# Gate and up weights fetched as whole 8 KB rows of two experts, in place of 4 KB half rows of four

## The chip, the cores and the metric

The kernel runs on one core of one Trainium2 chip. The metric is device time in microseconds (us) of one execution, taken as the median of three runs. The profile is of one further execution, whose own time is given beside its span.

## The reference, cut to what matters

Two layers run over 256 tokens of width 1024, all in float32. Each layer has a mixer (layer 0: a short convolution beside an attention with low-rank keys; layer 1: a chunkwise retention) and then a mixture of experts. The change touches the experts' weights alone. There are 32 experts to a layer, in 4 groups of 8, and each token uses two of them:

```python
N_EXPERTS, TOP_K, D_EXPERT = 32, 2, 256          # D_MODEL = 1024

def hier_moe(h, rg_w, rg_b, re_w, re_b, w_gate, w_up, w_down):
    ...
    def expert_step(acc, params):
        wg, wu, wd, cw = params                  # (1024, 256), (1024, 256), (256, 1024)
        y = (jax.nn.silu(hf @ wg) * (hf @ wu)) @ wd
        return acc + cw[:, None] * y.astype(jnp.float32), None
    ...
```

The three weights of an expert are 1 MB each, so a layer's experts are 96 MB (of 2^20 bytes), and every one of them is read.

## The kernel before, in words

**Slots and quads.** The routing gives each expert 32 slots for tokens. Four experts make a quad (`quad`, line 1095), which fills the 128 rows of TensorE's output; a layer has 8 quads. For each quad TensorE runs, in program order: the gate product (line 1110, u = 0), the scatter of the quad before it (line 1085), the up product (line 1110, u = 1), the gather of the next quad's tokens (line 1075), four transposes (lines 1134 and 1136), and the down product (line 1145). In the last quad line 1123 adds the residual between the scatter and the up product, and a scatter follows each half of the down product. A float32 matmul shows as two instructions in the trace, so one gate or up product is 64 instructions.

**Chunks.** Weights arrive in chunks of 2 MB, six to a quad (`CHUNKS`): r = 0 and 1 are gate, 2 and 3 are up, 4 and 5 are down; n counts the chunks of a layer, 48 in all. Partition p of a gate or up weight holds 8 rows of the matrix, which are 2048 floats (8 KB) that lie next to each other in memory. A chunk of before takes half of them, 1024 floats (4 KB), from all four experts of the quad: chunk 0 has the first half of the contraction (k = 0 to 3) and chunk 1 the second (k = 4 to 7). So the first 32 instructions of a product need the first chunk alone, and the last 32 the second. Down rows are 4 KB, and 2 KB in a layer's last quad, where the two down chunks are the two halves of the columns.

**Places.** Nine places in SBUF are used in turn (`PLACES`, `PLACE_ORDER`). Six are one run of 16 KB to a partition and take a chunk in one DMA; two (`MIXED`) are two runs of 8 KB and take two DMAs; one (`SPLIT_PLACE`) is a run of 12 KB and one of 4 KB and takes two (`load_three`, `load_fourth`). `pieces` counts a chunk's DMAs, from which `chunk` works out what to wait for.

**Order of the loads.** All of them are issued by SP, in program order (`load_chunk`, `load_run`, line 570). Before chunk n from the tenth on SP waits for the semaphore `chunk_used`, which TensorE raises once for each chunk that it is done with, so chunk n goes out when chunk n - 9 is released. In layer 0 the first three chunks go out in pieces of one expert between the last loads of the mixer's weights (`load_piece`, line 554). In layer 1 the first nine go out before the experts start, during the end of the retention. `use_chunk` (line 1090) is TensorE's wait for a landing.

**Who else waits.** ScalarE's silu waits for `chunk_used` to reach 6q + 4 (line 799), which is the end of the up product. Behind a layer's last chunk SP goes on to the next stage's loads.

The lines of the product, of before:

```python
for u in range(2):
    for half in range(2):
        ...
        w = use_chunk(l, CHUNKS * i + 2 * u + half)
        for kk in range(KD // 2):
            k = KD // 2 * half + kk
            for e in range(PER_QUAD):
                ins = pe.matmul(..., w[e][:, FE * kk:FE * (kk + 1)], ...)
        ins.then_inc(chunk_used, 1)
```

Of the kernel before, what the change touches and what calls it, by code (L numbers as in the profile page):

```python
# [29 lines left out]
D = 1024  # L30
SEQ = 256
TT = SEQ // P
KD = D // P
# [37 lines left out]
FE = 256  # L71
KF = FE // P
SLOTS = 32
# [3 lines left out]
CHUNKS = 6  # L77
PLACES = 9
SPLIT_PLACE = 8
LAYER_CHUNKS = CHUNKS * QUADS  # L80
PIECED = 3
PLACE_ORDER = ((3, 4, 0, 1, 7, 5, 8, 6, 2), (3, 4, 5, 7, 6, 8, 0, 1, 2))
# [81 lines left out]
def build(nc, a, out):  # L164
    ctx = ExitStack()
    with ctx:
# [190 lines left out]
        chunk_used = sem("chunk_used")  # L357
# [99 lines left out]
        def pieces(l, n):  # L457

            if l == 0 and n < PIECED:
                return PER_QUAD  # L460
            return 2 if PLACE_ORDER[l][n % PLACES] in (SPLIT_PLACE,) + MIXED else 1

        def chunk(l, n):

            ring = n % PLACES
            loads = sum(pieces(layer, m) for layer in range(l + 1)
                        for m in range(ring, LAYER_CHUNKS if layer < l else n + 1, PLACES))
            return places[PLACE_ORDER[l][ring]], chunk_ld[ring], 16 * loads
# [7 lines left out]
        xselT = M[:, 0:1024].rearrange("p (k s) -> p k s", k=KD)  # L476
# [6 lines left out]
        r = M[:, 4608:5120]  # L483
# [30 lines left out]
        wg_d = a["moe_w_gate"].rearrange("l e (p k) f -> (l e) p (k f)", k=KD)  # L514
        wu_d = a["moe_w_up"].rearrange("l e (p k) f -> (l e) p (k f)", k=KD)
# [14 lines left out]
        def _(sp):  # L530
# [18 lines left out]
            def load_piece(n, e):  # L549

                assert n < PIECED
                dst, ld, _ = chunk(0, n)
                src = (wg_d, wu_d)[n // 2][e, :, D * (n % 2):D * (n % 2 + 1)]
                sp.dma_start(dst[e], src).then_inc(ld, 16)

            def chunk_src(l, n):
                i, r = n // CHUNKS, n % CHUNKS
                four = slice(EXPERTS * l + PER_QUAD * i, EXPERTS * l + PER_QUAD * (i + 1))
                if r < 4:
                    return (wg_d, wu_d)[r // 2][four, :, D * (r % 2):D * (r % 2 + 1)]  # L560
                if i < QUADS - 1:
                    return wd_k[r - 4][four]
                rows = slice(KF * four.start, KF * four.stop)
                return wd_d[rows, :, HALF * (r - 4):HALF * (r - 3)]

            def load_run(at, l, n, e, count):

                ld, src = chunk(l, n)[1], chunk_src(l, n)
                rows = src.shape[0] // PER_QUAD
                sp.dma_start(at.rearrange("p (e n) -> p e n", e=rows * count),  # L570
                             src[rows * e:rows * (e + count)].rearrange("e p n -> p e n")).then_inc(ld, 16)
# [424 lines left out]
        def _(pe):  # L996
# [93 lines left out]
            def use_chunk(l, n):  # L1090

                at, ld, loaded = chunk(l, n)
                pe.wait_ge(ld, loaded)
                return at

            def quad(l, i):
                q = QUADS * l + i
                b = q % 2

                if q:  # L1100
                    pe.wait_ge(act_ready, q)
                for u in range(2):
                    for half in range(2):
                        if u == 0:
                            pe.wait_ge(gath_sb, 2 * q + half + 1)
                        w = use_chunk(l, CHUNKS * i + 2 * u + half)
                        for kk in range(KD // 2):
                            k = KD // 2 * half + kk
                            for e in range(PER_QUAD):
                                ins = pe.matmul(PS[SLOTS * e:SLOTS * (e + 1), GU, FE * u:FE * (u + 1)],  # L1110
                                                xselT[:, k, SLOTS * e:SLOTS * (e + 1)], w[e][:, FE * kk:FE * (kk + 1)],
                                                start=(k == 0), stop=(k == KD - 1))
                        ins.then_inc(chunk_used, 1)
                    if u == 0 and i:
                        if i == 1:
                            pe.wait_ge(third_ready, (8, 12)[l])
                        for h in range(2):
                            scatter(q - 1, 1 - b, h)
                    if u == 0 and i == QUADS - 1:
                        for c in range(4):  # L1120
                            h, t = c // 2, c % 2
                            pe.wait_ge(x_full, 4 * l + t + 1)
                            pe.matmul(PS[:, Z[c], :], ident, x[:, t, HALF * h:HALF * (h + 1)], start=False, stop=False)
                if i + 1 < QUADS:
                    gather(q + 1, 1 - b)
                if i == 0:
                    pe.wait_ge(route_ready, l + 1)

                pe.wait_ge(act_ready, q + 1)
                pe.wait_ge(weighted, q + 1)  # L1130
                if i:
                    pe.wait_ge(turn_sb, q)
                for k in range(KF):
                    pe.transpose(PS[:, TURN, P * k:P * (k + 1)], act_sb[:, P * k:P * (k + 1)], ident)
                for t in range(TT):
                    ins = pe.transpose(PS[:, TURN, 2 * P + P * t:2 * P + P * (t + 1)],  # L1136
                                       sel_w[b][:, t].rearrange("p e s -> p (e s)"), ident)
                ins.then_inc(turn_ps, 1)

                pe.wait_ge(turn_sb, q + 1)  # L1140
                if i + 1 < QUADS:
                    pe.wait_ge(gath_sb, 2 * (q + 2))
                def down(w, k, h, at):
                    for e in range(PER_QUAD):
                        ins = pe.matmul(PS[SLOTS * e:SLOTS * (e + 1), DOWN[h], :],  # L1145
                                        turn[b][:, P * k + SLOTS * e:P * k + SLOTS * (e + 1)],
                                        w[e][:, HALF * at:HALF * (at + 1)], start=(k == 0), stop=(k == KF - 1))
                    return ins

                if i < QUADS - 1:  # L1150
                    for k in range(KF):
                        w = use_chunk(l, CHUNKS * i + 4 + k)
                        ins = down(w, k, 0, 0)
                        if k == KF - 1:
                            ins.then_inc(down_ps, 1)
                        down(w, k, 1, 1).then_inc(chunk_used, 1)
                else:
                    for h in range(2):
                        w = use_chunk(l, CHUNKS * i + 4 + h)
                        down(w, 0, h, 0)  # L1160
                        down(w, 1, h, 1).then_inc(chunk_used, 1)
                        scatter(q, b, h)
# [34 lines left out]
            n = 4 * SUBLAYERS  # L1197
# [9 lines left out]
            for t in range(TT):  # L1207
                for k in range(KD):
                    ins = pe.matmul(PS[:, t, 0:LOWRANK], hT[:, k, P * t:P * (t + 1)], w_low[:, k, :],
                                    start=(k == 0), stop=(k == KD - 1))  # L1210
# [18 lines left out]
            for k in range(3):  # L1229
                for t in range(TT):  # L1230
                    at = 256 * (k % 2) + P * t
                    ins = pe.transpose(PS[:, k // 2, at:at + P], low[:, t, P * k:P * (k + 1)], ident)
# [6 lines left out]
            for t in range(TT):  # L1239
                for h in range(2):  # L1240
                    for k in range(2):
                        ins = pe.matmul(PS[:, 2 * t + h, 0:4 * QK], lowT[:, k, P * t:P * (t + 1)], w_uq[:, k, 4 * QK * h:4 * QK * (h + 1)],
                                        start=(k == 0), stop=(k == 1))
# [11 lines left out]
            for u, src in enumerate((q_sb, k_sb)):  # L1255
                pe.wait_ge(qk_ready, u + 1)
                for h in range(HEADS):
                    for t in range(TT):
                        at = 256 * (h % 2) + P * t
                        ins = pe.transpose(PS[0:QK, 4 * u + h // 2, at:at + P], src[:, t, h, :], ident)  # L1260
# [17 lines left out]
            for h in range(HEADS):  # L1278
# [11 lines left out]
                for j in range(3):  # L1290
                    ins = pe.transpose(PS[:, 2 + b, P * j:P * (j + 1)], prob[:, b, P * j:P * (j + 1)], ident)
# [14 lines left out]
            for k in range(4):  # L1306
                for t in range(TT):
                    at = 256 * (k % 2) + P * t
                    ins = pe.transpose(PS[:, 6 + k // 2, at:at + P], o_sb[:, t, P * k:P * (k + 1)], ident)
# [5 lines left out]
            for t in range(TT):  # L1315
                for h in range(2):
                    for k in range(KD):
                        if k == 4 and t + h == 0:
                            pe.wait_ge(oT_ready, 1)
                        ins = pe.matmul(PS[:, 2 * t + h, :], yT0[:, k, P * t:P * (t + 1)],  # L1320
                                        w_out0[k][:, HALF * h:HALF * (h + 1)], start=(k == 0), stop=(k == KD - 1))
# [47 lines left out]
            for part in range(2):  # L1369
                raw, ld, loaded = part_raw(part)  # L1370
# [4 lines left out]
                for t in range(TT):  # L1375
                    for k in range(4):
                        kk = 4 * part + k
                        ins = pe.matmul(PS[:, t, :], hT[:, kk, P * t:P * (t + 1)], raw[:, k, :], start=(kk == 0), stop=(kk == KD - 1))
# [5 lines left out]
            for c in range(1, RET_CHUNKS):  # L1384
                for i in range(4):
# [5 lines left out]
                    for t in range(TT):  # L1391
                        n = 2 * c + t
                        if n >= 4 and i == 0:
                            pe.wait_ge(ret_sb, n - 3)
                        for k in range(2):
                            kk = 2 * i + k
# [712 lines left out]
```

## Time and profile before

| | |
|---|---|
| median of three runs | 883.08 us (880.29 to 883.97) |
| the profiled execution | 882.97 us, span 881.1 us |
| TensorE's mean granted clock | 0.943 |
| TensorE busy | 770.1 us, 87% of the span |
| VectorE, ScalarE, GpSimd busy | 379.7, 208.2, 113.0 us |
| read from memory | 305.89 MB, of which the gate and up weights are 134 MB |
| layer 0's experts on TensorE | from 173.4 to 402.7 us |
| layer 1's experts on TensorE | from 647.9 to 871.1 us |

Times in the rows are counted from the start of the span; what lies around the span is 1.9 us. A busy TensorE isn't one at its peak, since the ends of its matmuls are modelled. PEclk of 1.00 is 2.4 GHz, and 0.50 is 1.2 GHz. The DMA share is the mean busy share of the core's 16 DMA engines and can come out a little over 1, because packets overlap; GB/s is what they moved.

### The profile page before, as it was taken

Reading aid. Unit: us, or ns where it says so; the run is one execution under the profiler, and the core shown is the slowest. Engines: PE = TensorE matmul, PEld = TensorE weight load, DVE = VectorE, ACT = ScalarE, POOL = GpSimd, SP = SyncE. Lnnn points to the kernel's source line nnn. Section 1 sums busy time; section 2 is a strip of 40 time slices with the busy share of each in tenths; the row PEclk is TensorE's granted clock in tenths of the full one; section 3 lists DMA queues with packets and bytes.
Section 4 is the critical chain, followed back from the end, with each engine's and each line's share of the span. In section 5 each row is a group of like instructions: output and inputs, shape, how many; then the busy total and the mean of one; then the engine's idle time right before and its main releaser. Section 6 shows DMA issues by size and latency. Waiting matters only on the chain.

```text
span 881.1 us, 11981 instructions
## 1 busy us (share of the span) xinstructions
PE 770.1 (87%) x5016; PEld 517.6 (59%) x5016; DVE 379.7 (43%) x711; ACT 208.2 (24%) x413; POOL 113.0 (13%) x53
## 2 busy tenths in 40 slices
PE   4798989799988888787989899989879999888874
PEld 1476864476645553533767788868666666635531
DVE  0576976720111101107789868996831111101004
ACT  0126530130101100102315335554221111101100
POOL 1000430010000000403297300000020000000210
PEclk9899999999998998989999999989989999988996
DMA  9999699999999999995875768689659999999993
GB/s 352 394 388 352 221 332 395 410 408 409 409 409 409 409 409 409 409 393 182 315 247 200 262 237 325 248 345 409 269 221 410 409 409 409 409 409 410 409 399 123
DMA packets 94546, 307.75 MB, mean 349 GB/s; under 512 B 9061, under 2 KB 10118, under 8 KB 94362
## 3 DMA queue, kind: packets, MB, share of 16 engines
q1 hardware_dynamic: 92248, 306.71, 90.1%
q8 instruction: 41, 0.67, 0.3%
q10 hardware_dynamic: 2242, 0.25, 0.2%
q14 instruction: 15, 0.12, 0.0%
HBM read 305.89 MB, written 1.05 MB: 348 GB/s over the span
## 4 chain that ended last, share of the span: by engine, by line
PE 49%; DMA 27%; DVE 7%; SPq 6%; POOL 6%; ACT 3%; issue 2%; DVEq 0%; ACTq 0%; POOLq 0%
DMA W<-in_moe_w_up 11%; PE PS L1110 8%; PE PS L1075 7%; DMA W<-in_moe_w_gate 6%; SPq L570 5%; PE PS L1085 4%; PE PS L1145 4%; PE PS L1217 3%; PE PS L1400 2%; PE PS L1398 2%; PE PS L1399 2%; DMA M<-in_moe_w_gate 2%; PE PS L1445 2%; PE PS L1447 2%; PE PS L1446 2%
## 5 line engine op out<-in xcount | busy, mean ns | idle before, releaser
L1075 PEld LDWEIGHTS PS<-M,x 128*128 128x128 f32 x512 | 123.2, 335 | 7.4 <-issue 5.8
L1075 PE MATMUL PS<-M,x 128*128 128x128 f32 x512 | 126.2, 407 | 1.4 <-DVE M L1686 1.4
L1110 PE MATMUL PS<-W,M 128*32 128x256 f32 x1456 | 100.9, 392 | 14.6 <-DMA W<-in_moe_w_gate 8.4
L1712 DVE TENSOR_TENSOR M<-M,PS 128x256 f32<-128x256 f32 x16 | 6.7, 421 | 217.9 <-ACT M L800 217.9
L1110 PEld LDWEIGHTS PS<-W,M 128*32 128x32 f32 x1456 | 53.9, 112 | 57.5 <-issue 25.5
L1478 DVE TENSOR_TENSOR w_lo<-W,w_hi 128x1024 fp32r<-128x1024 f32 x50 | 77.4, 1585 | 9.0 <-ACT w_hi L922 9.0
L1398 PE MATMUL PS<-w_hi,h_hi 128*128 128x512 f32 x176 | 70.9, 403 | 4.7 <-DVE w_lo L1478 4.6
L792 ACT ACTIVATE M<-PS,mod_c 128x128 f32<-128x128 f32 x128 | 48.2, 457 | 102.3 <-PE PS L1075 102.3
L800 ACT ACTIVATE M<-PS 128x256 f32<-128x256 f32 x16 | 6.1, 384 | 273.0 <-PE PS L1110 273.0
L922 ACT ACTIVATE w_hi<-W 128x1024 fp32r<-128x1024 f32 x50 | 51.6, 1058 | 78.5 <-PE PS L1400 41.1
L1399 PE MATMUL PS<-w_lo,h_hi 128*128 128x512 f32 x176 | 69.3, 394 | 0.0
L1085 PE MATMUL PS<-M 128*128 128x512 f32 x128 | 66.4, 662 | 3.2 <-DVE M L1706 3.2
L1400 PE MATMUL PS<-w_hi,h_lo 128*128 128x512 f32 x176 | 69.1, 393 | 0.0
L2060 POOL TENSOR_TENSOR x<-x,ln_g 128x1024 f32<-128x1024 f32 x6 | 15.2, 2526 | 396.7 <-PE PS L1075 359.7
L1145 PE MATMUL PS<-W,M 128*32 128x512 f32 x328 | 56.8, 740 | 8.8 <-DVE M L1714 8.8
L1110 PE MATMUL PS<-M 128*32 128x256 f32 x536 | 51.1, 407 | 12.1 <-DMA M<-in_moe_w_gate 7.4
L1714 DVE COPY M<-PS 128x512 f32<-128x512 f32 x16 | 11.1, 692 | 104.8 <-PE PS L1136 104.8
L1085 PEld LDWEIGHTS PS<-M 128*128 128x128 f32 x128 | 25.5, 213 | 42.1 <-issue 33.6
L1706 DVE TENSOR_TENSOR M<-PS,gates 128x512 f32<-128x512 f32 x32 | 22.1, 692 | 60.0 <-PE PS L1145 60.0
L1217 PE MATMUL PS<-hT,W 128*128 128x256 f32 x192 | 44.5, 379 | 0.0
L1110 PEld LDWEIGHTS PS<-M 128*32 128x32 f32 x536 | 26.2, 115 | 29.3 <-issue 17.5
L1145 PE MATMUL PS<-M 128*32 128x512 f32 x172 | 34.5, 722 | 9.7 <-DVE M L1714 9.7
(293 smaller groups left out, 1098.7 us busy)
## 6 DMA issues: line engine op xcount, KB each, us to landing
W<-in_moe_w_up SPq DMA_DIRECT2D x18, 2048.0 KB, 21.2
W<-in_moe_w_gate SPq DMA_DIRECT2D x18, 2048.0 KB, 22.0
W<-in_moe_w_down SPq DMA_DIRECT2D x17, 2048.0 KB, 23.6
W<-in_ret_w_in SPq DMA_DIRECT2D x24, 1024.0 KB, 6.4
M<-in_ada_mix_w SPq DMA_DIRECT2D x27, 512.0 KB, 8.1
M<-in_ada_ffn_w SPq DMA_DIRECT2D x24, 512.0 KB, 6.3
W<-in_ada_ffn_w SPq DMA_DIRECT2D x24, 512.0 KB, 5.2
W<-in_ada_mix_w SPq DMA_DIRECT2D x20, 512.0 KB, 9.0
```

Source lines behind the costliest of these rows:

```text
L570: sp.dma_start(at.rearrange("p (e n) -> p e n", e=rows * count), src[rows * e:rows * (e + count)].rearrange("e p n -> p e n")).then_inc(ld ...
L792: ins = act.activation(xselT[:, k, :], PS[:, GATH[k // 4], P * (k % 4):P * (k % 4) + P], ACT.Identity, bias=mod_c[:, 2 * l + 1, 0, k:k + 1 ...
L922: act.activation(w_hi[q % 4][:, :], raw, ACT.Copy).then_inc(w_hi_ready, 1)
L1075: ins = pe.matmul(o, xk[:, t, k, :], sel[b][:, t].rearrange("p e s -> p (e s)"), start=(t == 0), stop=(t == TT - 1))
L1085: ins = pe.matmul(PS[:, Z[2 * h + t], :], turn[b][:, 2 * P + P * t:2 * P + P * (t + 1)], y_sb[:, HALF * h:HALF * (h + 1)], start=(q % QUAD ...
L1110: ins = pe.matmul(PS[SLOTS * e:SLOTS * (e + 1), GU, FE * u:FE * (u + 1)], xselT[:, k, SLOTS * e:SLOTS * (e + 1)], w[e][:, FE * kk:FE * (kk ...
L1145: ins = pe.matmul(PS[SLOTS * e:SLOTS * (e + 1), DOWN[h], :], turn[b][:, P * k + SLOTS * e:P * k + SLOTS * (e + 1)], w[e][:, HALF * at:HALF ...
L1217: ins = pe.matmul(PS[:, bank, 256 * half:256 * half + 256], w_conv[j][:, k, P * c:P * (c + 1)], hT[:, k, :], start=(k == 0), stop=(k == KD ...
L1398: pe.matmul(PS[:, n % 4, :], h_hi[:, tok], hi[:, k, :], start=(kk == 0), stop=False)
L1399: pe.matmul(PS[:, n % 4, :], h_hi[:, tok], lo[:, k, :], start=False, stop=False)
L1400: ins = pe.matmul(PS[:, n % 4, :], h_lo[:, tok], hi[:, k, :], start=False, stop=(kk == KD - 1))
L1478: eng.tensor_tensor(w_lo[q % 4][:, :], half_raw(q)[0], w_hi[q % 4][:, :].bitcast(F32), ALU.subtract)\
```

## The change

A gate or up chunk holds whole rows of two experts: chunk r = 0 or 2 has experts 0 and 1 of the quad, chunk r = 1 or 3 has experts 2 and 3. Size, place and order of the chunks stay. A DMA whose run holds whole experts copies 8 KB rows. The split place can't hold its second pair of experts in one run, so it takes three DMAs there (8 KB rows of one expert, 4 KB rows of half an expert, 4 KB rows of the other half). The three chunks of layer 0 that go out in pieces still go out in pieces of 4 KB rows. TensorE waits for both chunks of a product ahead of its first matmul, and releases the first at the second expert's last matmul and the second at the fourth expert's. The matmuls and their order stay.

```diff
@@ pieces
             if l == 0 and n < PIECED:
                 return PER_QUAD
+            if PLACE_ORDER[l][n % PLACES] == SPLIT_PLACE and n % CHUNKS < 4:
+                return 3
             return 2 if PLACE_ORDER[l][n % PLACES] in (SPLIT_PLACE,) + MIXED else 1
@@ load_piece
-                src = (wg_d, wu_d)[n // 2][e, :, D * (n % 2):D * (n % 2 + 1)]
+                src = (wg_d, wu_d)[n // 2][2 * (n % 2) + e // 2, :, D * (e % 2):D * (e % 2 + 1)]
@@ chunk_src
                 if r < 4:
-                    return (wg_d, wu_d)[r // 2][four, :, D * (r % 2):D * (r % 2 + 1)]
+                    return (wg_d, wu_d)[r // 2][four.start + 2 * (r % 2):four.start + 2 * (r % 2 + 1)]
@@ load_run
                 ld, src = chunk(l, n)[1], chunk_src(l, n)
+                if n % CHUNKS < 4:
+                    if e % 2 == 0 and count % 2 == 0:
+                        sp.dma_start(at.rearrange("p (e n) -> p e n", e=count // 2),
+                                     src[e // 2:(e + count) // 2].rearrange("e p n -> p e n")).then_inc(ld, 16)
+                        return
+                    for j in range(0, count, 2):
+                        width = D * min(2, count - j)
+                        sp.dma_start(at[:, D * j:D * j + width],
+                                     src[(e + j) // 2, :, D * (e % 2):D * (e % 2) + width]).then_inc(ld, 16)
+                    return
@@ quad
                 for u in range(2):
+                    w = use_chunk(l, CHUNKS * i + 2 * u) + use_chunk(l, CHUNKS * i + 2 * u + 1)
                     for half in range(2):
                         if u == 0:
                             pe.wait_ge(gath_sb, 2 * q + half + 1)
-                        w = use_chunk(l, CHUNKS * i + 2 * u + half)
                         for kk in range(KD // 2):
                             k = KD // 2 * half + kk
                             for e in range(PER_QUAD):
                                 ins = pe.matmul(PS[SLOTS * e:SLOTS * (e + 1), GU, FE * u:FE * (u + 1)],
-                                                xselT[:, k, SLOTS * e:SLOTS * (e + 1)], w[e][:, FE * kk:FE * (kk + 1)],
+                                                xselT[:, k, SLOTS * e:SLOTS * (e + 1)], w[2 * e + half][:, FE * kk:FE * (kk + 1)],
                                                 start=(k == 0), stop=(k == KD - 1))
-                        ins.then_inc(chunk_used, 1)
+                                if k == KD - 1 and e % 2:
+                                    ins.then_inc(chunk_used, 1)
```

## Rows read from the trace of the kernel before

**Rows 1.** The page: DMA share and GB/s in 40 equal slices.

```profile
DMA  9999699999999999995875768689659999999993
GB/s 352 394 388 352 221 332 395 410 408 409 409 409 409 409 409 409 409 393 182 315 247 200 262 237 325 248 345 409 269 221 410 409 409 409 409 409 410 409 399 123
```

**Rows 2.** Busy time by stretch, 4 KB rows streaming; last columns: clock, DMA share, GB/s.

```profile
160.00:375.00 215.00, 188.28 (x1564) 120.40 (x1563) 36.84 (x115) 31.71 (x79) 14.92 (x6) 0.93 1.03 409
660.00:842.00 182.00, 161.44 (x1380) 104.07 (x1371) 22.85 (x52) 23.80 (x63) 9.41 (x4) 0.95 1.02 409
```

**Rows 3.** The timeline of TensorE, up products of quads that wait for landings.

```profile
291.81 1.93 PE L1110 MATMUL PS<-W,M 128*32 128x256 f32 x32 [1.06 <-DMA W<-in_moe_w_up]
...
353.38 1.93 PE L1110 MATMUL PS<-W,M 128*32 128x256 f32 x32 [1.06 <-DMA W<-in_moe_w_up]
```

**Rows 4.** The chain that ended last, layer 0: one quad paced by TensorE.

```profile
208.55 3.59 PE PS L1110 x64
212.14 7.82 PE PS L1075 x32
...
221.60 3.64 PE PS L1145 x32
...
232.32 3.64 PE PS L1110 x64
```

**Rows 5.** The chain that ended last, from the last gate landing of layer 0.

```profile
375.28 3.47 PE PS L1110 x32
378.75 3.63 PE PS L1085 x8
382.38 3.43 PE PS L1123 x8
385.81 3.64 PE PS L1110 x64
```

**Rows 6.** The timeline of TensorE, last gate product of layer 1, its two halves.

```profile
837.10 1.93 PE L1110 MATMUL PS<-W,M 128*32 128x256 f32 x32 [0.42 <-DMA W<-in_moe_w_gate]
842.18 3.24 PE L1110 MATMUL PS<-W,M 128*32 128x256 f32 x32 [3.15 <-DMA W<-in_moe_w_gate]
```

**Rows 7.** Busy time by stretch, the last gate half of each layer.

```profile
375.20:378.80 3.60, 3.52 (x33) 1.71 (x34) 0.00 (x0) 0.00 (x0) 0.00 (x0) 0.55 1.04 414
842.10:845.50 3.40, 3.32 (x33) 1.79 (x33) 0.00 (x0) 0.00 (x0) 0.00 (x0) 0.58 1.03 410
```

**Rows 8.** Busy time by stretch, 2 KB rows streaming.

```profile
851.00:859.00 8.00, 6.25 (x77) 3.07 (x79) 1.11 (x2) 1.67 (x2) 0.00 (x0) 1.00 1.05 387
392.00:400.00 8.00, 7.04 (x36) 1.53 (x28) 2.19 (x4) 0.00 (x0) 0.00 (x0) 0.79 1.06 384
```

**Rows 9.** The DMA view of 409 to 410 us, inside a lone load of 8 KB rows.

```profile
DMA packets 55, 0.45 MB, mean 451 GB/s; under 512 B 0, under 2 KB 0, under 8 KB 0
...
q1 hardware_dynamic: 55, 0.45, 106.2%
```

**Rows 10.** SP's timeline at the start of layer 1's experts.

```profile
634.08 0.48 SPq L570 DMA_DIRECT2D M<-in_moe_w_up  x1
657.75 0.37 SPq L570 DMA_DIRECT2D W<-in_moe_w_up  x1
659.48 2.09 SPq L570 DMA_DIRECT2D W<-in_moe_w_down  x2
662.93 0.37 SPq L570 DMA_DIRECT2D M<-in_moe_w_gate  x1
...
674.31 0.37 SPq L570 DMA_DIRECT2D M<-in_moe_w_gate  x1
```

**Rows 11.** The chain that ended last, first gate and up product of layer 1.

```profile
655.83 7.04 PE PS L1110 x128
```

**Rows 12.** Busy time by stretch, ahead of SP's first issue in layer 1's experts.

```profile
650.00:658.00 8.00, 8.00 (x69) 6.98 (x72) 0.00 (x0) 3.62 (x9) 4.73 (x2) 0.91 0.01 3
```

## The prediction

> **What bounds the kernel now.** I read the page's 40 slices first. From slice 8 to slice 17 and from slice 31 to slice 38 the DMA engines are full and move 408 to 410 GB/s without a dip [rows 1]; these are the experts of the two layers. The busy time by stretch says the same: 409 GB/s at a DMA share of 1.02 to 1.03, over 215 us and over 182 us [rows 2]. In a stretch that streams without a gap, time is bytes over rate, whatever TensorE does beside it. Next I asked the timeline whether TensorE keeps up. In the later quads it stands still until an up chunk has landed, at 291.81 and again, two quads on, at 353.38 [rows 3]: 61.57 us, or 30.8 us for a quad. Six chunks of 2 MB at 409 GB/s are 30.8 us as well. A quad that TensorE paces itself takes 23.8 us, from 208.55 to 232.32 [rows 4]. So TensorE has 7 us to spare in a quad, and the loads set the pace.
>
> The ends of each layer differ. From the landing of the last quad's second gate chunk (375.28 in layer 0) the chain runs on TensorE alone: the second half of the gate product, a scatter, the residual, and an up product whose chunks are there [rows 5]. Layer 1 has the same chain from 842.18 [rows 6]. What a faster stream gives is thus counted up to these two landings.
>
> **The change part by part.** *Longer rows, gain.* Each of the 16 DMA engines moves one row after another. At 409 GB/s a 4 KB row costs 16 x 4096 / 409 = 160.2 ns [rows 2]. Where 2 KB rows stream, the rate is 387 and 384 GB/s, 85.0 ns a row at their mean [rows 8]. The second 2 KB of a row thus cost 75.2 ns, and 85.0 - 75.2 = 9.8 ns are a fixed cost per row. An 8 KB row in place of two of 4 KB saves it once: 310.6 ns in place of 320.4. The trace has one load of 8 KB rows, the retention's decay table. In its middle 55 packets, all of 8 KB or more, kept 16 engines 106.2% busy for 1 us, 309 ns each [rows 9]; against 320.4 that is 11.4 ns. A row of 8 KB therefore does move as one packet. It is a lone load, so I take 9.8 from the full streams, and keep 11.4 as the upper end; the lower end is no gain at all, a rival below.
>
> The Trainium skill (DMA: Bandwidth & Descriptors, "Why small descriptors are slow (HBM only)") puts the fixed cost of a packet at some 3 cycles, which at the page's 850 MHz I estimate at 3.5 ns; by it the whole change would come to 885.5 us. The rows of this case show a larger cost (9.8 ns), and I go by them.
>
> How many rows? In layer 0 all stretches from the fourth chunk on (issued at about 151 us) lie in the full stream. Gate and up chunks from there to the landing that counts are 27, or 54 MB; five of them sit in the split place, where half stays in 4 KB rows, which leaves 49 MB, 6272 rows of 8 KB, 392 to an engine. 392 x 9.8 ns = **3.8 us**. In layer 1 the stream is full from the tenth chunk on; that makes 23 gate and up chunks, 46 MB, less 2 MB for the split place: 352 rows an engine, **3.4 us**. The chunks behind the two landings hold nobody up: the last up chunks land two chunks (9.9 us) after, and TensorE comes to them 10.5 us after [rows 5], later still with the change.
>
> *The wait for both chunks, in the middle.* TensorE now idles while the first chunk of a pair lies there, and has 64 instructions to do after the second lands instead of 32. I cost this at nothing in the middle quads: the 7 us to spare cover it. After an up pair has landed, TensorE has 3.6 us of up product, 7.8 of gather, 1.6 of transposes and the wait for their copy, and 3.6 of down product [rows 4], 16.7 us; the next gate pair lands 20.1 us after (four chunks). If that cover goes, the third rival holds.
>
> *The same wait at the two ends, loss.* Behind the last gate landing the chain now has 64 instructions, not 32. The 32 took 3.47 and 3.24 us because the clock there was granted at 0.55 and 0.58, mostly the 1.2 GHz level, after TensorE had stood still for 3 us; the half ahead of it, at 2.4 GHz, took 1.93 with its tail [rows 6, 7], and 128 in a row took 7.04, or 1.76 for 32 [rows 11]. If the clock comes back as late as now, the added 32 run at 2.4 GHz and cost **1.8 us** in each layer. Bounds: 0, if all 64 run at 2.4 GHz (3.6 [rows 5] against 3.47), and 3.5, if all 64 run at 1.2 GHz (7.0). I take the middle one: the pause ahead of the landing is 20.1 - 16.7 = 3.4 us, much as it is now.
>
> *The later release, loss at one place.* The first chunk of a pair is now released with the second. Behind that release SP waits, in order, with every later load. In the stream this is hidden by the four chunks (20 us) that SP has queued ahead. At the start of layer 1's experts it isn't: all nine places are full, the DMA engines are idle from 650 to 658 us [rows 12], and SP's first issue comes at 657.75, when the first 32 of the 128 instructions from 655.83 are done [rows 10, 11]. Now it comes after some 60 of them: 655.83 + 60/128 x 7.04 = 659.1, plus the same delay, 659.3. The queue starts **1.5 us** later, and all of layer 1's stream with it. Behind it the second issue (659.48) hardly moves, and the pause in SP's issues until 674.31 is covered, as four chunks keep the engines busy to about 680.
>
> *The small edits.* Seven chunks in the split place take three DMAs instead of two. SP issues a DMA in 0.37 us when its queue has room [rows 10], behind 20 us of queued loads: nothing. The three early chunks in pieces keep count, size and row length: nothing. The matmuls, ScalarE's and VectorE's work and GpSimd's queue stay; silu still waits for the fourth release, at the end of the up product.
>
> **The sum.** -3.8 + 1.8 in layer 0, which moves all that follows by 2.0 us; +1.5 - 3.4 + 1.8 = -0.1 in layer 1. Together -2.1 us from the profiled execution's 882.97, which is 0.1 below the median shown: **880.9 us**. About 0.5%, or 4.4 us, is what a measurement of this kernel can tell from no change, so this is within it. With the terms at their bounds the case spans 876.0 (11.4 ns, no cost at the ends) to 884.3 (both ends at 3.5).
>
> **The rivals.** *First: the ends cost nothing.* The full gate product might meet a clock that is at 2.4 GHz, as TensorE's pauses shift by several microseconds. The price is the 3.6 us of the two ends, and the time 877.3. For it: an up half after a wait of 1.06 us took 1.93 us, the high level [rows 3]. Against: both last gates met the low level after 3 us [rows 6, 7], and the wait won't be short.
>
> *Second, slower: long rows stream no faster.* Something else than the row might set 409 GB/s. Then only the waits remain: +1.5 + 3.6 = 5.1 us, or 888.1. It decides from a saving below 5.1 us / 744 rows = 6.9 ns a row: under that the kernel gets slower. For it: the 309 ns are from a lone load, and the rate of 2 KB rows was read in short stretches at the layers' ends. Against: the DMA share is over 1 with 2 KB and with 4 KB rows [rows 2, 8], so the engines and not the memory are what is full, and the two estimates agree.
>
> The Trainium skill (DMA: Bandwidth & Descriptors, "SWDGE vs HWDGE vs iDMA") says of the transfers that GpSimd issues that a packet is best kept to 4096 B, which, if it held for SP's, would split the long rows and give this rival. The trace disagrees for SP's queue, with 55 packets out of 55 at 8 KB [rows 9].
>
> *Third, slower: TensorE becomes the bound.* It will wait longer, and so might run more at 1.2 GHz. A quad of 23.8 us with its gate and up products (7.2 us) wholly at that level takes 31.0, over the 30.1 of the faster stream. Over the nine or so quads that wait for landings this adds 8 us, and 3.4 more at the ends: 892. It decides once over 6.3 us of a quad's TensorE work run at half speed. Against: the halves now run at the high level after their waits [rows 3].
>
> **How the numbers follow.** Forecast 0.64, first rival 0.18, second 0.11, third 0.07. The range 876.8 to 885.2 holds the forecast with nearly all its bounds and the first rival, and leaves out the two slower ones, 0.18 in all. Faster by over 0.5% (under 878.7): most of the first rival and a sixth of the forecast, 0.25. Slower by over 0.5% (over 887.5): the third rival and half of the second, 0.13. The rest, 0.62, is within.
>
> **What would show it.** In the profile after, the rate in the middle of the experts should rise from 409 to some 417 GB/s, and the distance between the up products of waiting quads fall from 30.8 to 30.1 us. DMA packets should fall by about 14,700 (115 MB that now go as 8 KB rows). TensorE's waits at line 1110 should come ahead of runs of 64 and never of 32. The last gate should take 5.0 to 5.3 us, and SP's first issue in layer 1's experts should come 3.4 us after the gate product starts, not 1.9. A rate still at 409 makes the first step wrong; a quad paced by TensorE at over 30 us, the second; a last gate of 3.5 or 7 us, the third.

## The result and the profile after

The changed kernel takes **875.95 us** (median of 20 runs, 872.61 to 880.04). The kernel before, run beside it 20 times, takes 880.46 us (876.82 to 883.97). The ratio is 0.9948, 95% interval [0.9933, 0.9962]: 4.6 us faster. The change was timed three times more, beside the kernel before each time: 0.9953, 0.9938 and 0.9941. The mean of the four is 0.9945, or -4.8 us. The forecast was -2.1 us and 880.9.

The page of the changed kernel, the share and rate of the DMA engines in 40 slices and the count of packets:

```profile
DMA  9999699999999999995865668789658999999994
GB/s 352 393 389 359 220 322 391 412 418 416 414 417 419 414 414 419 416 385 168 321 243 201 244 212 320 277 338 404 260 248 353 415 420 413 416 418 418 415 408 163
DMA packets 79939, 307.75 MB, mean 351 GB/s; under 512 B 9174, under 2 KB 10231, under 8 KB 65035
```

Busy time by stretch after: the long streams of both layers, then the last gate product of each (PE, PEld, DVE, ACT, POOL with counts, then clock, DMA share, GB/s):

```profile
160.00:371.00 211.00, 176.78 (x1533) 119.19 (x1531) 36.85 (x115) 31.73 (x80) 14.13 (x6) 0.96 1.02 416
662.00:840.00 178.00, 152.32 (x1300) 101.73 (x1292) 22.85 (x52) 23.80 (x63) 8.38 (x4) 0.97 1.02 417
371.60:376.80 5.20, 5.10 (x65) 2.84 (x66) 0.00 (x0) 0.00 (x0) 0.16 (x1) 0.73 1.01 415
840.00:844.00 4.00, 3.85 (x65) 2.64 (x66) 0.00 (x0) 0.00 (x0) 1.02 (x1) 1.00 1.03 424
```

The streams run at 416 and 417 GB/s where they ran at 409 [rows 1, 2], and there are 14,607 packets fewer than the 94,546 of before. Both are what the forecast said (some 417, about 14,700).

TensorE's timeline after, two gate products that wait for landings, two quads apart:

```profile
280.59 2.10 PE L1123 MATMUL PS<-M 128*32 128x256 f32 x33 [3.55 <-DMA M<-in_moe_w_gate]
...
340.83 5.02 PE L1123 MATMUL PS<-W,M 128*32 128x256 f32 x64 [3.37 <-DMA W<-in_moe_w_gate]
```

From 280.59 to 340.83 are 60.24 us, 30.1 for a quad, as forecast (30.8 before [rows 3]). The second product took 5.02 us where one at full clock takes 3.66; in the middle the loads hide the wait for both chunks, as an experiment below shows on 4 KB rows.

The chain that ended last, from the last gate landing of each layer to the statistics behind it:

```profile
371.70 4.95 PE PS L1123 x64
376.65 3.63 PE PS L1098 x8
380.28 3.43 PE PS L1137 x8
383.72 3.66 PE PS L1123 x64
...
389.73 1.97 PE PS L1159 x16
...
399.14 0.71 DVE stats L1737
...
840.15 3.66 PE PS L1123 x64
...
856.90 1.97 PE PS L1159 x16
...
866.31 0.71 DVE stats L1737
```

The landing of layer 0 comes 3.6 us earlier than at 375.28 [rows 5]. Behind it stand 64 instructions in place of 32. They took 4.95 us in layer 0 (the clock granted at 0.73), close to the 5.0 to 5.3 of the forecast, and 3.66 in layer 1, at a clock of 1.00. In a second profile of the changed kernel they took 4.93 and 5.35, and in three later ones 3.66 and 3.66, 3.66 and 5.35, 5.35 and 5.35. So of ten last gates six met a granted clock of 0.68 to 0.73, and four one of 1.00. The chain of layer 0 in the first of the three later profiles:

```profile
370.48 3.66 PE PS L1123 x64
...
387.22 3.18 PE PS L1159 x16
```

SP's timeline after, at the start of layer 1's experts:

```profile
633.48 0.44 SPq L574 DMA_DIRECT2D M<-in_moe_w_up  x1
658.86 0.38 SPq L574 DMA_DIRECT2D W<-in_moe_w_up  x1
659.28 3.40 SPq L583 DMA_DIRECT2D W<-in_moe_w_down  x2
662.72 0.51 SPq L574 DMA_DIRECT2D M<-in_moe_w_gate  x1
```

The first gate product starts at 655.24, SP's first issue follows 3.62 us after; before it was 1.92 [rows 10, 11]. The later release thus costs 1.7 us there, where 1.5 was forecast. From this issue to the last gate landing the stream takes 181.29 us in place of 184.43, that is 3.1 us less, and 181.42 against 185.04 in a second pair of profiles, 3.6 less (forecast: 3.4).

### The profile page after: what moved, and what is told of

It reads as the page before. It is cut to its first block, busy times and chain, and to the rows that moved or that the text cites. A ratio compares the mean times of both kernels' runs of the same rounds, so it can differ in the third digit from the quotient of the medians.

```text
span 876.3 us, 12003 instructions
## 1 busy us (share of the span) xinstructions
PE 752.5 (86%) x5016; PEld 518.7 (59%) x5016; DVE 380.3 (43%) x711; ACT 207.8 (24%) x413; POOL 113.0 (13%) x53
## 4 chain that ended last, share of the span: by engine, by line
PE 40%; DMA 32%; DVE 11%; POOL 6%; SPq 5%; ACT 3%; issue 2%; DVEq 0%; POOLq 0%; ACTq 0%
DMA W<-in_moe_w_gate 13%; PE PS L1123 10%; DMA M<-in_moe_w_gate 7%; PE PS L1088 6%; PE PS L1098 3%; PE PS L1159 3%; PE PS L1231 3%; DMA W<-in_ada_ffn_w 3%; SPq L579 2%; PE PS L1459 2%; PE PS L1461 2%; PE PS L1460 2%; DMA W<-in_ada_mix_w 2%; PE PS L1223 2%; DMA M<-in_ada_mix_w 2%
## 5 line engine op out<-in xcount | busy, mean ns | idle before, releaser
L1123 PE MATMUL PS<-W,M 128*32 128x256 f32 x1456 | 112.0, 399 | 25.9 <-DMA W<-in_moe_w_gate 16.8
L1123 PEld LDWEIGHTS PS<-W,M 128*32 128x32 f32 x1456 | 64.1, 115 | 72.0 <-issue 48.1
L1123 PE MATMUL PS<-M 128*32 128x256 f32 x536 | 76.9, 398 | 13.9 <-DMA M<-in_moe_w_gate 11.3
L1098 PE MATMUL PS<-M 128*128 128x512 f32 x128 | 59.7, 607 | 3.3 <-DVE M L1720 3.3
L1123 PEld LDWEIGHTS PS<-M 128*32 128x32 f32 x536 | 39.0, 115 | 26.4 <-issue 20.4
L1159 PE MATMUL PS<-W,M 128*32 128x512 f32 x328 | 44.2, 595 | 8.8 <-DVE M L1728 8.8
L1098 PEld LDWEIGHTS PS<-M 128*128 128x128 f32 x128 | 22.8, 189 | 34.7 <-issue 27.8
L1412 PEld LDWEIGHTS PS<-w_hi,h_hi 128*128 128x128 f32 x176 | 33.9, 193 | 12.5 <-DVE w_lo L1492 5.2
```

What stands on the lines that cost most here:

```text
L1098: ins = pe.matmul(PS[:, Z[2 * h + t], :], turn[b][:, 2 * P + P * t:2 * P + P * (t + 1)], y_sb[:, HALF * h:HALF * (h + 1)], start=(q % QUAD ...
L1159: ins = pe.matmul(PS[SLOTS * e:SLOTS * (e + 1), DOWN[h], :], turn[b][:, P * k + SLOTS * e:P * k + SLOTS * (e + 1)], w[e][:, HALF * at:HALF ...
L1412: pe.matmul(PS[:, n % 4, :], h_hi[:, tok], hi[:, k, :], start=(kk == 0), stop=False)
```

## The experiments

**The waits without the rows.** The theory is the sum: rows -7.2, waits +5.1. Its rivals: TensorE's clock gives the waits back, or the rows bring more. This kernel is the one before with the waits and the releases of the change. Its rows stay at 4 KB. The kernel before and the changed one were profiled once more beside it.

```
+ pair = [use_chunk(l, CHUNKS * i + 2 * u + half) for half in range(2)]
  for half in range(2):
...
-     w = use_chunk(l, CHUNKS * i + 2 * u + half)
+     w = pair[half]
...
-     ins.then_inc(chunk_used, 1)
+         if k == KD - 1 and e % 2:
+             ins.then_inc(chunk_used, 1)
```

> The chunks of before (4 KB half rows of four experts), with the wait for both chunks and the later release. My prediction's terms: 1.5 us at the start of layer 1 and 1.8 at each end, 5.1 us slower than before, ratio 1.006; rate 409 GB/s. Theory A: the start costs 1.5 us, but the two ends together give back some 2.6 us (the chains behind the last landings at 2.4 GHz), so about 1 us faster than before, ratio 0.996 to 1.001.

> The kernel before, unchanged, for a second profile of the chains behind the last gate landings (from that landing to the first statistics of the sublayer's end: 27.4 us in layer 0 and 28.9 in layer 1 of the first profile). Theory A (the clock there is a trait of the kernel): again 27 to 29 us with the last gate half at 3.2 to 3.5 us. Theory B (the clock's fall lands by chance): one of the two is 25 to 26 us, with the gate half at 1.7 to 1.9.

> The changed kernel, unchanged, for a second profile. Theory A (waiting for pairs leaves the chain behind the last landing at 2.4 GHz): 26 to 27.5 us from the last gate landing to the first statistics in both layers, as in the first profile (27.4 and 26.2). Theory B (chance): one of them 28 us or more. The rate of the stream is 416 to 417 GB/s by either.

884.21 us, ratio 1.0042 [1.0022, 1.0061]: the waits alone cost 3.7 us [1.9, 5.4], and the rate in layer 0's stream stays at 409 GB/s. The whole interval is above nothing, and the forecast's 5.1 lies inside it. The second look at the kernel before took 883.02 us, at the changed one 876.60.

The chain of the kernel before in its second profile, at the down product of each layer:

```profile
376.51 3.36 PE PS L1110 x32
...
392.92 3.54 PE PS L1145 x16
...
860.39 3.39 PE PS L1145 x16
...
871.22 0.71 DVE stats L1723
```

Here the first 16 instructions of the down product took 3.54 and 3.39 us, and 3.43 and 2.83 in the first profile of this kernel; in the changed kernel they take 1.97 in nine of the ten cases of its five profiles (3.18 in the one shown above), and 1.97 also in the kernel with the waits alone. Both profiled executions of before stand 2.5 us over the median of its 20 runs, and these 16 instructions, 1.46 + 0.86 us and 1.57 + 1.42 us longer than 1.97, are about as much. That they are the whole of it is argued, not shown.

**The long rows without the waits at the ends of the stream.** The changed kernel, but the last gate pair of each layer and the first of layer 1 keep half rows of four experts, with a wait for each chunk.

```
+HALVED = ((1, 0, 0), (0, QUADS - 1, 0), (1, QUADS - 1, 0))
+        def whole(l, n):
+            return n % CHUNKS < 4 and (l, n // CHUNKS, n % CHUNKS // 2) not in HALVED
...
+                    both = whole(l, n)
+                    if both:
+                        w = use_chunk(l, n) + use_chunk(l, n + 1)
...
+                        if not both:
+                            w = use_chunk(l, n + half)
```

> The changed kernel, with the old half rows and the old waits for three gate products alone: the last quad's in each layer and the first quad's in layer 1. My prediction's terms: the start gives back 1.5 us and each end 1.8, less 0.3 for shorter rows in each last gate, so 4.5 us faster than the change, ratio to before 0.990. Theory A: the start gives back 1.5 us, the ends nothing or a loss of up to 2 us, as the last pair of pauses is split again: 0.993 to 0.996 of before.

872.46 us, 0.9901 [0.9873, 0.9929], or -8.7 us. This is nearly twice the gain of the change. Its chain shows what is late next, the landing of the last up pair:

```profile
359.94 22.51 DMA W<-in_moe_w_up
382.58 3.72 PE PS L1135 x64
...
388.66 1.97 PE PS L1174 x16
...
398.07 0.71 DVE stats L1752
...
821.23 21.91 DMA W<-in_moe_w_up
843.28 3.72 PE PS L1135 x64
```

**The clock at the last gate.** If the clock that TensorE meets behind the last landing sets the ends' price, useless matmuls in its wait should change the time. They compute nothing that is used. In the kernel before, seven stand ahead of the last gate's second half (3.2 us in the trace); in the changed one, nine ahead of the last gate pair (4.1 us). A third kernel has the last up pair in halves too, beside the three pairs above, and a fourth adds six matmuls ahead of its last gate halves (2.8 us).

```
+                    if u == 0 and i == QUADS - 1:
+                        for _ in range(9):
+                            pe.matmul(PS[:, TURN, 0:256], ident, cst[:, 0:256], start=True, stop=True)
```

> The kernel before, with seven extra matmuls of no use (3.0 us, the identity against constants into a PSUM bank that is free there) ahead of the wait for the second half of the last gate product in each layer. Theory A (the pause ahead of the landing puts the clock at 1.2 GHz, which the gate half and, once more, the down product pay for): the last gate half falls from 3.2 to 3.5 us to 1.8 to 2.0, the chains behind the landings from 27.4 to 28.9 us to 24.4 to 26, and the time by 3 to 5 us (ratio 0.994 to 0.997). Theory B (the clock there is chance): the chains stay at 27 to 29 us in at least one layer, and the ratio is within 0.998 to 1.002.

> The changed kernel, with nine such matmuls (3.9 us) ahead of the wait for the last gate pair in each layer. Theory A: the full gate product there takes 3.6 to 3.8 us in both layers, not 4.9 to 5.4, and the time falls by some 3 us against the change, ratio to before 0.990 to 0.992. Theory B: no change beyond chance, 0.994 to 0.996.

> The hybrid, with old half rows and old waits for the last quad's up product too. In the hybrid the chain waits for that product's second landing. If the wait for two chunks costs what the added 32 instructions take, this gives 1.7 us at each end less 0.3 for the shorter rows: 2.8 us faster than the hybrid, ratio to before 0.987. If the clock takes that back, 0.990.

> The same, with six extra matmuls (2.6 us) ahead of the second halves of the last gate products. Theory A: a further 0 to 3 us, where the gate half was still at 1.2 GHz: 0.984 to 0.987. Theory B: the same as without them.

With the filling the last gate took 3.66 and 3.59 us in the changed kernel, and its second half 1.93 in both layers in the kernel before; the pauses were filled and the gate product ran at the high clock. The times: 0.9988 [0.9967, 1.001] for before with it, 0.994 [0.9917, 0.9962] for the changed kernel with it, 0.9911 [0.9878, 0.9943] for the up pair in halves, 0.9918 [0.9891, 0.9945] with six matmuls. None of the three with filling differs measurably from its kernel without it, nor the up pair in halves from the version above. TensorE's timeline of the kernel before with its seven matmuls says why there:

```profile
371.22 3.29 PE L1108 MATMUL PS<-cst 128*128 128x256 f32 x14
374.44 1.93 PE L1113 MATMUL PS<-M 128*32 128x256 f32 x32
...
390.18 3.44 PE L1148 MATMUL PS<-W,M 128*32 128x512 f32 x16 [1.53 <-DMA W<-in_moe_w_down]
```

TensorE was early, and the down product waited 1.53 us for its own chunk (1.79 in layer 1). So in the kernel before the last down chunk stands close behind the chain, and a faster gate alone brings at most part of its microseconds. With the last up pair in halves the chain came to that landing too, with a wait of 1.44 us; it gained nothing on the version above. These runs do not price the clock alone, though. The gate half starts at 374.44 as soon as the filling ends, without a wait for its landing, and so do the last gates behind the nine and the six matmuls. The weights had landed before, and the filling may have held the gate up by part of what the clock gave back.

**One end at a time.** Of the halves above, either only layer 1's first gate, or only the two last gates; the changed kernel was timed on the same chip. The two last gates were timed on two more chips.

```
+HALVED = ((1, 0, 0),)
...
+HALVED = ((0, QUADS - 1, 0), (1, QUADS - 1, 0))
```

> The changed kernel with old half rows and the old wait for one product alone, the first gate of layer 1, whose chunks land before the stream begins. Prediction's term: 1.5 us faster than the change. By the profiles of the wait alone 1.9. Ratio to the change 0.998, and SP's first issue 1.9 us after that gate starts, not 3.6.

> The changed kernel with old half rows and old waits for the last gate of each layer alone. Prediction's terms: 1.8 us less at each end, and 0.3 us lost to shorter rows, 3.0 us faster than the change, ratio to it 0.9966. If the ends cost next to nothing, as the chains of four profiles say (27.4 and 27.0 us with the change, 27.4 and 28.1 before), the ratio is 0.999 to 1.001, and the hybrid's gain over the change is the start's alone.

> The changed kernel again, timed beside the two others on one chip, as their base. Ratio to before 0.993 to 0.9965.

> The changed kernel with old half rows and old waits for the last gate of each layer alone, a second time, beside the change on another chip. Ends of 1.8 us each: 3.0 us faster than the change. Ends of nothing: within 1 us of it. The first time gave 0.9908 against 0.9953 of before, 4.0 us.

> The changed kernel as their base, a further time. Ratio to before 0.9935 to 0.997.

> The changed kernel with old half rows and old waits for the last gates alone, on the same chip. By its two runs so far 3.4 to 4.0 us faster than the change; by the wait at the ends alone with short rows (1.5 us) it would be 0.9.

> The changed kernel as the base of both. Ratio to before 0.993 to 0.997.

The two last gates in halves: 0.9908, 0.9899 [0.9871, 0.9927] and 0.9923, beside the change's 0.9953, 0.9938 and 0.9941 on the same chips. The differences are -4.0, -3.4 and -1.6 us, in the mean **-3.0**, good to some 1.5. The forecast's prices give -3.6 for the ends and +0.6 for 64 rows of 8 KB an engine that are halves again, -3.0 as well. The first gate of layer 1 in halves: 0.9943 [0.9922, 0.9963], 0.9 us below the change on that chip, where 1.5 was priced; this is less than a measurement of this size can tell. SP's timeline of that kernel shows that the delay itself is gone; its first gate product starts at 650.26, and the issue follows after 1.93 us:

```profile
652.19 0.38 SPq L581 DMA_DIRECT2D W<-in_moe_w_up  x1
653.92 3.79 SPq L590 DMA_DIRECT2D W<-in_moe_w_down  x2
```

**The same split on the kernel before, 4 KB rows throughout:** the wait for both chunks only at the last gate of each layer, or everywhere but there and at layer 1's first gate.

```
+                    both = u == 0 and i == QUADS - 1
...
+                    both = not (u == 0 and i == QUADS - 1) and (l, i, u) != (1, 0, 0)
```

> The kernel before, with the wait for both chunks and the later release for the last gate product of each layer alone. If the ends cost what the prediction said (1.8 us each): 3.6 us slower than before, ratio 1.004. If the clock gives it back at the down product: 0.999 to 1.001, and the chains from the landing to the first statistics stay at 27 to 28 us.

> The kernel before, with the wait for both chunks everywhere but at these two places and at layer 1's first gate. Prediction: hidden, ratio 0.999 to 1.001. If the fewer and longer pauses leave the clock at 2.4 GHz behind them: up to 3 us faster, 0.9965 to 0.999, which the prediction lacked.

At the ends: 883.08 us, 1.0017 [0.9998, 1.0035], or +1.5 us [-0.2, 3.1]. In the middle: 0.9994 [0.9969, 1.002], nothing. The chain of the first one, from the last gate landing of both layers:

```profile
374.72 6.05 PE PS L1113 x64
...
844.00 5.23 PE PS L1113 x64
```

The 64 instructions took 6.05 and 5.23 us, against 3.47 and 3.24 for the 32 of before [rows 5, 6]. The product is 2.6 and 2.0 us longer, though the timing, with its +1.5, shows less than their sum. Up to the first statistics the chain takes 28.5 and 27.7 us, against 27.4 and 28.9 in the first profile of before, as the first 16 of the down product took 1.97 here in both layers.

**Does work behind the landing reach the end?** If the chain behind the last gate had room, the ends could cost nothing, as the first rival says. So the changed kernel got eight useless matmuls on that chain in each layer, behind the gate product.

```
+                    if u == 0 and i == QUADS - 1:
+                        for _ in range(8):
+                            pe.matmul(PS[:, TURN, 0:256], ident, cst[:, 0:256], start=True, stop=True)
```

> The changed kernel with eight extra matmuls of no use (3.4 us at 2.4 GHz) behind the last gate product of each layer, on the chain itself. If work behind the landing goes into the time in full: 6.8 us slower than the change, ratio to it 1.0078. If the chain has slack behind the gate (another landing, or a clock that comes back): 2 to 5 us, and the added work of the wait for both chunks, half as much, would cost 1 to 2.5 in all.

884.14 us, 1.0038 [1.0019, 1.0057], beside the change's 0.9941 on the same chip: 0.0097, or 8.5 us, with an uncertainty of some 2.5. Its chain:

```profile
370.99 5.35 PE PS L1123 x64
376.34 3.65 PE PS L1130 x16
379.99 3.43 PE PS L1098 x8
383.42 3.43 PE PS L1140 x8
...
840.54 6.30 PE PS L1123 x64
846.85 3.65 PE PS L1130 x16
850.50 3.43 PE PS L1098 x8
```

The added matmuls and the scatter behind them take 7.08 us (3.65 + 3.43) where the scatter alone took 3.63, so 3.4 us more in each layer and 6.9 in all. All of it came back in the time. There is no room behind that landing in the changed kernel, and added work there has its price.

## Why the prediction missed

**The direction and the mechanism held.** The rows stream faster at the rate that was forecast, a quad of 30.1 us hangs on the loads, the middle waits are hidden, and the ends and the start cost time. The second rival (no faster stream) falls by 416 GB/s; the third (TensorE becomes the bound) by the 30.1 us and by the middle waits' 0.9994. The first rival (the ends cost nothing) falls by the eight added matmuls, and by the -3.0 us of the last gates in halves; but the high clock that it counted on came at four of ten last gates.

**The base.** The sum was made against the profiled execution's 882.97, and the median of three runs, 883.08, seemed to bear it out. The median of 20 runs is 880.46. Of the 4.95 us between 880.9 and 875.95, 2.5 are this. The prediction's -2.1 on 880.46 would be 878.4. A profiled execution of this kernel can stand 2.5 us from the median, and three runs did not show it.

**The step that failed: "Longer rows, gain".** It was priced at -7.2 us, 744 rows an engine at 9.8 ns, and came out larger, by three routes. The change less the waits alone is -4.8 - 3.7 = -8.5 us, good to some 2. The version with three pairs in halves gains 8.7 us though 64 of these rows are at 4 KB again (the pair at the start of layer 1 is not among the 744); with 64 x 9.8 ns = 0.6 for them it is -9.3, good to some 2.5. The last gates in halves gain 7.9 us in the mean; with 0.6 for their rows and the start's 0.9 to 1.5, -9.4 to -10.0, good to some 2. So the timings put the rows at 8.5 to 10 us, 11.4 to 13.4 ns a row. The lone load's 11.4 ns, which the prediction kept as its upper end, was the nearer price. The forecast's -7.2 is inside the error of the first route and at the edge of the second's. The change brought 2.7 us more than the -2.1 of the forecast. By the first route 1.3 of them are rows and 1.4 are waits that were priced too dear; by the two others nearly all are rows.

The traces find part of what was missing. Twelve profiles can be compared: five with 4 KB rows (the kernel before twice, and the three with changed waits) and seven with long rows and both chunks awaited at the last gates (the change five times, the first gate in halves, the eight added matmuls). In layer 1, from SP's first issue to the last gate landing, the stream takes 184.87 us with 4 KB rows and 181.45 with long ones on the mean, 3.4 less, as forecast. In layer 0, from the issue of the fourth chunk to the last gate landing, it takes 225.0 and 220.5, 4.5 less (good to some 0.6) where 3.8 was forecast. The lines of the fourth chunk in the first profile of each kernel, before and after, whose landings are 375.28 and 371.70:

```profile
150.96 0.43 SPq L570 DMA_DIRECT2D W<-in_moe_w_up  x1
...
150.80 0.43 SPq L574 DMA_DIRECT2D W<-in_moe_w_up  x1
```

Together that is 8.0 us, or 10.7 ns a row. Why layer 0 gained more than its rows at 9.8 ns stays open, and so does the other 0.5 to 2 us of the timings' 8.5 to 10. They may lie in work that the records don't single out, or in the timings' own error.

The Trainium skill (DMA: Bandwidth & Descriptors, "Why small descriptors are slow (HBM only)") has a fixed cost of some 3 cycles for each packet, by which the sum of the prediction, an estimate with 3.5 ns a packet, came to 885.5 us. The traces differ, with 9.8 ns by the rates of 2 and 4 KB rows and 10.7 by the streams' lengths, and so does the time, with 11.4 and more; the kernel got faster, not slower. The preference of the Trainium skill for packets of up to 4096 B (DMA: Bandwidth & Descriptors, "SWDGE vs HWDGE vs iDMA") is told of GpSimd's transfers, and SP's queue does not follow it here: 14,607 packets are gone, so 8 KB rows moved whole.

**The waits** were priced well enough: 5.1 us in all, measured 3.7 [1.9, 5.4] on 4 KB rows, and the ends -3.0 us against -3.0 on the long ones. That these two agree so closely is partly luck, as the three differences behind the mean lie 2.4 us apart. The instructions alone say less: the ten last gates of the change took 4.6 us on the mean, the last halves of before 3.4 in its two profiles, 1.2 more where 1.8 was priced. On 4 KB rows the ends alone came to +1.5 [-0.2, 3.1], below the 3.6 priced. The profiles alone would have misled here: from the last landing to the first statistics layer 0 takes 27.39 us before and 27.44 after, as though 32 more instructions were free. Before, the down product's 16 met a low clock (3.43 us, granted at 0.54) and after they did not (1.97). Why the clock is low there in one execution and not in another, behind much the same pause, the runs don't show.

**The range** went from 876.8; with the base at 880.46 and the row at 11.4 ns the same sum gives 880.46 - 8.5 + 5.1 = 877.1, inside it, and 1.1 from the measured time. The prediction's own lowest case, 876.0 (11.4 ns, no cost at the ends), which the range leaves out, meets the measured time by luck: its base was 2.5 us too high, and the ends were not free. On the base of 880.46 the first rival's time is 874.8 and the forecast's 878.4, and the measured one lies between them; it is the experiments that decide, and not the number.

## What to carry to other kernels

Where a stream is full, price a row length by the rows of two lengths in the trace and by a lone load, and let the range reach to both prices: the 1.6 ns between them were 1.2 us here, over half of the gain that was forecast. That the dearer one was nearer is shown for this kernel alone. Merge waits only where work covers them; where a chain hangs on a landing, at the start and the end of a stream, keep the small chunk and its own wait (the version with both, 0.9901 of before, is among the fastest of these kernels and 4 us under the change). Take the base of a forecast from many runs, as a profiled execution is one draw.

## What the runs showed of the hardware

Single executions differ by several us in a stretch whose code is the same. From the statistics of layer 0 to layer 1's first gate, where only the rows of some loads differ between these kernels, 20 profiles took between 250.4 and 256.1 us; the clock granted there was 0.97 in the shortest and 0.94 in the longest. Stretches at 0.95 lie between 252.3 and 255.6, so the clock is not shown to be the whole of it. The change itself is 4.8 us, so two profiles side by side do not measure it.

Rows of 8 KB from SP's queue left the DMA engines as full as before (share 1.02) and moved 1.8% more. The time gained 0.5%, since the streams are some 390 of the 880 us and the waits took part of it back.
